# More landing places for gathered expert rows, lent by an idle weight ring

## The edit

Rows of experts may also land in the weight ring. From slot 64 (the third unit) on, u rows go round 14 places: 8 in ring places 0 to 3 and their own 6; v rows have 8 in ring places 4 to 7 and their own 6. In layer 1 (from slot 160) u has its own 6 and 8 in ring places 6 to 9, v its own 6 and 12 in ring places 0 to 5. Each place has its own semaphore, and a gather waits until the row that held its place was used. Before the first row into the ring GpSimd waits for the query projections (`unit_done`, `U_KV`), and before v slot 170 for all weights. The weights of the output projection of layer 1, which use ring places 4 to 7, are asked for only after the last v row of layer 0 has been used. The diagonal weights keep their 6 places.

```diff
+RING_ROWS = UNIT // D
...
+def in_ring(*slots):
+    return tuple(ROWS + RING_ROWS * s + i for s in slots for i in range(RING_ROWS))
...
+OWN_PLACES = tuple(range(ROWS))
+RING_FROM, LAYER_1 = 2 * SLOTS, 5 * SLOTS
+U_TURNS = ((0, OWN_PLACES), (RING_FROM, in_ring(0, 1, 2, 3) + OWN_PLACES), (LAYER_1, OWN_PLACES + in_ring(6, 7, 8, 9)))
+V_TURNS = ((0, OWN_PLACES), (RING_FROM, in_ring(4, 5, 6, 7) + OWN_PLACES),
+           (LAYER_1, OWN_PLACES + in_ring(0, 1, 2, 3, 4, 5)))
+
+V_LATE = LAYER_1 + ROWS + 2 * RING_ROWS
+
+
+class Places:
+
+
+    def __init__(self, turns):
+        self.of, self.count, self.last = [], [], []
+        times, holder = collections.Counter(), {}
+        for n in range(UNITS * SLOTS):
+            first, turn = [t for t in turns if t[0] <= n][-1]
+            p = turn[(n - first) % len(turn)]
+            self.of.append(p)
+            self.last.append(holder.get(p))
+            holder[p] = n
+            times[p] += 1
+            self.count.append(times[p])
+        self.used = sorted(times)
...
+        def row_at(own, p):
+            if p < ROWS:
+                return own[:, p, :]
+            slot, i = divmod(p - ROWS, RING_ROWS)
+            return ring[:, slot, i * D:(i + 1) * D]
...
-            sp.wait_ge(dots, 5 * SLOTS)
-            for u in range(U_WQ, U_O1 + 4):
+
+            sp.wait_ge(dots, LAYER_1)
+            for u in range(U_WQ, U_O1):
+                load(u)
+            sp.wait_ge(v_used, LAYER_1)
+            for u in range(U_O1, U_O1 + 4):
                 load(u)
...
                 for k in range(first, first + GROUP):
                     n = part(u, k)
-                    if n >= ROWS:
-
-                        pool.wait_ge(dots, n - ROWS + 1)
-                    rows(tables_u[layer], B.u_rows, u_in, u, k)
+                    if n == RING_FROM:
+
+                        pool.wait_ge(unit_done, U_KV)
+                    if u_places.last[n] is not None:
+                        pool.wait_ge(dots, u_places.last[n] + 1)
+                    rows(tables_u[layer], B.u_rows, u_places.of[n], u_in, u, k)
...
-                    if n >= ROWS:
-
-                        pool.wait_ge(v_used, n - ROWS + 1)
-                    rows(tables_v[layer], B.v_rows, v_in, u, k)
+                    if n == V_LATE:
+                        pool.wait_ge(unit_done, N_UNITS)
+                    if v_places.last[n] is not None:
+                        pool.wait_ge(v_used, v_places.last[n] + 1)
+                    rows(tables_v[layer], B.v_rows, v_places.of[n], v_in, u, k)
...
-                pe.wait_ge(v_in[n % ROWS], 16 * (n // ROWS + 1))
+                pe.wait_ge(v_in[v_places.of[n]], 16 * v_places.count[n])
...
-                row = B.v_rows[:, n % ROWS, :]
+                row = row_at(B.v_rows, v_places.of[n])
...
-                    dve.wait_ge(u_in[n % ROWS], 16 * (n // ROWS + 1))
-                    r = B.u_rows[:, n % ROWS, :]
+                    dve.wait_ge(u_in[u_places.of[n]], 16 * u_places.count[n])
+                    r = row_at(B.u_rows, u_places.of[n])
```

More of the change, by code:

```diff
@@ L10 @@
+import collections
 from contextlib import ExitStack
@@ L222, in build @@
         w_in = [sem(f"w_in{i}") for i in range(RING)]
-        u_in = [sem(f"u_in{i}") for i in range(ROWS)]
-        v_in = [sem(f"v_in{i}") for i in range(ROWS)]
+        u_places, v_places = Places(U_TURNS), Places(V_TURNS)
+        u_in = {p: sem(f"u_in{p}") for p in u_places.used}
+        v_in = {p: sem(f"v_in{p}") for p in v_places.used}
         unit_done = sem("unit_done")
@@ L381, in _, with rows @@
             pool.memset(B.att[:], 0.0).then_inc(att_clear, 1)
-            def rows(table, to, arrived, u, k):
-                n = part(u, k)
+            def rows(table, own_rows, place, arrived, u, k):
                 pool.indirect_dma_start(
-                    to[:, n % ROWS, :], None, table,
-                    bass.IndirectOffsetOnAxis(ap=B.expert[:, u, k:k + 1], axis=0)).then_inc(
-                    arrived[n % ROWS], 16)
+                    row_at(own_rows, place), None, table,
+                    bass.IndirectOffsetOnAxis(ap=B.expert[:, u, k:k + 1], axis=0)).then_inc(arrived[place], 16)
             def gather_up(layer, g):
```

## What the kernel has to compute

```python
def _peer(h, w_pq, sub_keys, u_tab, v_tab):
    ...
    def block(args):
        xb, ib, gb = args
        a = jnp.einsum('td,thkd->thk', xb.astype(F32), u_tab[ib].astype(F32))
        w = gb * jax.nn.gelu(a, approximate=False)
        return jnp.einsum('thk,thkd->td', w, v_tab[ib].astype(F32))
...
for l in range(DEPTH):
    mix = _hgrn2(...) if l < N_A_LAYERS else _swa_sink(...)
    h = _layernorm(DN_ALPHA * h + mix, ...)
    h = _layernorm(DN_ALPHA * h + _peer(h, ...), ...)
```

## Baseline

| | before |
|---|---|
| runs, us | 859.08, 859.5, 878.28 |
| median, us | 859.5 |
| the profiled execution's own time, us | 867.05 |
| its span, slowest core, us | 864.9 |
| spans of the 8 cores, us | 848.7 to 864.9 |
| VectorE, TensorE, GpSimd busy | 58%, 66%, 43% of the span |
| gathers (software queue) | 202.02 MB, 71.5% of the 16 DMA engines' span |
| all DMA, mean over the span | 297 GB/s |

### Profiler output for the unedited kernel

How to read it: one execution, slowest core, us unless ns; L and a number is a source line. 1 busy time by engine, 2 the same in 40 slices (tenths; PEclk the granted TensorE clock), 3 DMA queues, 4 the chain that set the end, 5 groups by cost and what they waited for, 6 DMA issues and landing times.

```text
span 864.9 us, 8138 instructions; the slowest of 8 cores (848.7 to 864.9 us)
## 1 busy us (share of the span) xinstructions
PE 572.7 (66%) x2824; PEld 314.2 (36%) x2824; DVE 503.1 (58%) x1351; ACT 104.3 (12%) x224; POOL 370.6 (43%) x413
## 2 busy tenths in 40 slices
PE   7999999359769778766776766654235488504233
PEld 5988958226335444222222222221002156301000
DVE  2997537187665586447774487544654422557434
ACT  3332211030100010000100001000100122210000
POOL 2100001435646656555666556455564300256650
PEclk9999999669889989998889899899555679955555
DMA  8998337949999999999999999999999899799995
GB/s 289 332 337 288 113 115 253 321 120 313 321 304 288 329 323 334 330 312 316 324 325 318 327 326 323 317 337 328 329 296 331 271 352 318 230 361 298 326 330 193
DMA packets 65640, 257.20 MB, mean 297 GB/s; under 512 B 7312, under 2 KB 7456, under 8 KB 60608
## 3 DMA queue, kind: packets, MB, share of 16 engines
q0 software_dynamic: 55648, 202.02, 71.5%
q1 hardware_dynamic: 9952, 54.66, 18.5%
HBM read 256.52 MB, written 0.13 MB: 297 GB/s over the span
## 4 chain that ended last, share of the span: by engine, by line
DMA 43%; PE 25%; DVE 15%; issue 9%; POOL 5%; ACT 1%; another core or an unknown queue 1%; SPq 1%; POOLq 0%; DVEq 0%
DMA v_rows<-v_dram,expert 23%; DMA u_rows<-u_dram,expert 18%; PE ps L736 7%; PE ps L430 3%; POOL v_rows L385 3%; DVE u_rows L1378 3%; PE ps L443 3%; POOL u_rows L385 2%; PE ps L740 2%; DMA raw<-stream_dram 2%; DVE tmp L1109 2%; PE ps L501 1%; PE ps L685 1%; DVE lo L275 1%
## 5 line engine op out<-in xcount | busy, mean ns | idle before, releaser
L1378 DVE SCALAR_TENSOR_TENSOR u_rows<-u_rows,ps 128x1024 f32<-128x1024 f32 x192 | 232.4, 1220 | 217.7 <-DMA u_rows<-u_dram,expert 166.9
L736 PE MATMUL ps<-v_rows,weight 128*128 128x512 f32 x512 | 271.5, 680 | 122.7 <-DVE weight L1391 56.3
L385 POOL DMA_INDIRECT u_rows<-u_dram,expert x192 | 180.9, 942 | 221.1 <-DVE expert L1348 134.8
L385 POOL DMA_INDIRECT v_rows<-v_dram,expert x192 | 180.6, 941 | 185.3 <-PE ps L736 104.1
L736 PEld LDWEIGHTS ps<-v_rows,weight 128*128 128x128 f32 x512 | 104.7, 216 | 282.3 <-issue 183.7
L740 PE MATMUL ps<-v_rows,weight 128*32 128x256 f32 x512 | 63.3, 601 | 130.1 <-DVE weight L1391 46.8
L740 PEld LDWEIGHTS ps<-v_rows,weight 128*32 128x32 f32 x512 | 14.7, 139 | 177.9 <-DMA v_rows<-v_dram,expert 102.0
L976 ACT ACTIVATE gelu<-dot 128x2 f32<-128x2 f32 x96 | 19.4, 203 | 468.4 <-DVE u_rows L1378 344.1
L430 PE MATMUL ps<-xT_t,raw 128*128 128x160 f32 (+1 forms) x288 | 42.9, 309 | 0.0
L430 PEld LDWEIGHTS ps<-xT_t,raw 128*128 128x128 f32 x288 | 41.1, 190 | 1.2 <-issue 0.2
L1391 DVE TENSOR_SCALAR weight<-ident,gelu,gate 128x128 f32<-128x128 f32 x128 | 39.3, 357 | 0.0
(11 more groups left out here) (293 smaller groups left out, 600.8 us busy)
## 6 DMA issues: line engine op xcount, KB each, us to landing
raw<-stream_dram SPq DMA_DIRECT2D x45, 1024.0 KB, 18.3
u_rows<-u_dram,expert POOLq DMA_INDIRECT x192
v_rows<-v_dram,expert POOLq DMA_INDIRECT x192
ln_par<-ln_dram SPq DMA_DIRECT2D x4, 512.0 KB, 12.8
keys_t<-keys_dram SPq DMA_DIRECT2D x2, 1024.0 KB, 11.7
xT_t<-xT_dram SPq DMA_DIRECT2D x4, 256.0 KB, 7.1
raw<-stream_dram SPq DMA_DIRECT2D x2, 512.0 KB, 6.4
ln_par_b<-ln_b_dram SPq DMA_DIRECT2D x4, 256.0 KB, 15.3
```

The lines of the kernel that those rows point to most:

```text
L385: pool.indirect_dma_start(to[:, n % ROWS, :], None, table, bass.IndirectOffsetOnAxis(ap=B.expert[:, u, k:k + 1], axis=0)).then_inc(arrived ...
L736: last = pe.matmul(acc[:, f], B.weight[:, n % ROWS, :], row[:, f], start=first, stop=end, skip_group_check=True)
L1378: dve.scalar_tensor_tensor(r, r, 1.0, h, ALU.mult, ALU.mult, accum_out=B.dot[:, u, k:k + 1]).then_inc(dots, 1)
```

## Timing with the edit

Run time went up by 1.5%.

| | before | with the change |
|---|---|---|
| median, us | 860.79 | 876.42 |
| ratio (95% interval) | | 1.015 (1.010 to 1.020) |
| the profiled execution's own time, us | 867.05 | 879.75 |
| its span, slowest core, us | 864.9 (core 3) | 877.7 (core 1) |
| spans of the 8 cores, us | 848.7 to 864.9, mean 857.4 | 849.9 to 877.7, mean 860.3 |

The kernel became 1.5% slower; that is clear of noise, but whether it is 2% is not decided. The median of before here includes a run made beside the change. The ratio compares fast runs alone; the two medians, each with one run in a slower state, would give 1.018. The last two lines are read from the instructions of all eight cores, in one profiled execution of each kernel. The mean span grew by 2.9 us, the slowest by 12.8; core 1 alone, the slowest with the change, grew by 15.4 us (862.3 to 877.7).

What follows compares the result with a forecast made beforehand. The prediction took the DMA, not the number of waiting rows, as the bound. Gains of 4 us (units 2 to 4), 4 us (end of layer 0) and 1 us (layer 1) made 9 us: 850.5 us, 8 times in 10 between 838 and 862.

Steps and rivals of the forecast that it cites:

- Idle DMA in units 2 to 4, 4 us back: Layer 0, 350 to 680 us: about 7.5 us of idle DMA, of which rows queued earlier take back half, 4 us.
- The end of layer 0, 4 us earlier: Last v row of layer 0 queued some 20 us earlier, output projection's weights behind it: rows end perhaps 4 us sooner.
- Layer 1, a stall bridged, 1 us: Layer 1, DMA nearly at the plain rate: a stall of the dots behind the second head's choice is bridged, 1 us.
- The rival: From 350 to 697 us, 28 gathers crowd: 320 falls to 300 GB/s, 23 us more, about 882 us; slower 0.07.

## Afterwards

### Why the prediction was wrong

It forecast 850.5 us, 9 us faster, with 838 to 862 as the range; the kernel took 876.4 us, 1.5% more than before. The bound was named rightly: the DMA is full where the change acts, and no byte goes away. Of the three gains that were added on top, the first two turned into a loss, and the third came out on the mean of the cores but not on the slowest, which sets the time. The main cause of the measured time is what happened on that core, core 1, whose span grew by 15.4 us: 7.9 us because layer 0 ended late, and 7.5 us in layer 1, where the rows of the second head were asked for so late that the DMA ran short and the last rows landed in a bunch.

**Idle DMA in units 2 to 4, 4 us back.** The prediction took the idle share of the 16 DMA engines for room that more queued rows could use. A part of it was used: from 350 to 640 us the share rose from 0.98 to 0.99 and the rate from 323 to 327 GB/s on the mean of the cores, about 1 MB or 3 us of DMA work. But the last dot of layer 0 came 4.7 us later (681.4 against 676.7 us on the mean of the cores). A row is usable only when all 16 engines have delivered their part: before, the first and the last part of a gather were 10 to 12 us apart at the end of the layer, and with 28 places 20 to 29 us. The Trainium skill says the same in "DMA: Bandwidth & Descriptors", section "Why a DMA increments its semaphore by 16 and not by 1": the engines of one DMA finish independently, and only the full count means that all data has landed. The trace agrees, with the 10 and 29 us above. In the middle of the layer a row took 39 us from issue to landing instead of 17. The faster engines ran ahead with parts of later rows, while the last one sets when a row is there: with the ring in layer 0 alone, 15 of the 16 parts of the layer's last row were there by 683.5 us on one core, and the last came at 699.7. When the fifth unit alone went back to 12 places, the spread fell to 8 to 11 us. Why the last dot then came later than before, and not at the same time, is not shown.

**The end of layer 0, 4 us earlier.** The prediction had the rows of layer 0 end sooner because the last v row would be queued some 20 us earlier. It was asked for 24 us earlier, and the last v product still came 2.5 us later (686.2 against 683.7 us). An issue ahead of time didn't bring the row sooner, because the queue before it was no shorter. The stream of layer 1's weights, which starts when the last dot is done, started 4.3 us later, and layer 1's first experts came 4.0 us later. The DMA was meanwhile only 0.33 busy from 680 to 700 us on the slowest core. Late parts of rows were the path there, not the idle engines: with the weights asked for as soon as their ring places were free, the hole was filled, and the last dot came 22 us later still (707.4 against 685.5 us with the change on the same chip). The likely reason is that the late engine had to carry its share of the weights too. The same page of the Trainium skill, in "Queues, rings and completion order", says that each engine takes turns between the queues that have work for it; the 22 us agree with that. The new order of the output projection's weights cost nothing that could be measured: alone it gave a ratio of 1.000 (0.996 to 1.003).

**Layer 1, a stall bridged, 1 us.** On the mean of the cores this came true: from its first row asked for to the end, layer 1 took 117.9 us instead of 119.0, and on core 0 a stretch with the DMA 0.63 busy became one of 1.00. The step failed in that it took this for every core. On cores 1 and 3, the two slowest with the change, layer 1 took 7.5 and 9.3 us more. With 14 and 18 places GpSimd asks for all 30 rows that it may ask for of the first head within 35 us, and must then wait for the second head's experts, which are chosen under that queue. On one die of the chip this choice, counted from the first head's first experts to the second head's, took 49.3 us instead of 35.0 (on the other 24.9 instead of 25.6). Most of this is hidden, since before the second head's rows had to wait for a place anyway, until 45.2 to 50.1 us after the first rows on the four cores of that die. With the change they were asked for after 45.6 and 47.4 us on two of the cores, but after 51.4 and 52.8 us on cores 3 and 1. On core 1 that is 15.5 us later on the clock (806.6 against 791.2 us); the DMA was 0.70 busy from 800 to 820 us, where it had been 1.00, and 11.46 us of VectorE's work were left after 860 us.

Two comparisons on one other chip bear this out. There the change cost 1.9%, and the same kernel with the ring in units 3 and 4 alone 0.3%; core 1 was the slowest core of both, layer 1's first experts came at the same time on it (760.0 and 760.5 us), and the whole 12.3 us between the ends (883.2 and 870.9 us) arose in layer 1: GpSimd stood still for 15.36 us, then the rows landed in a bunch and left VectorE 16.11 us of work after 860 us. And with the weights asked for early and the same places in layer 1, core 1 asked for the second head's rows 42.4 us after the first ones instead of 51.3, and its layer 1 took 114.5 us instead of 122.7. A longer choice alone is not enough: with the ring coming in only with the second head the choice took 36.4 us, with the ring in layer 1 alone on the same chip 49.1 us, the second head's rows were asked for 49.7 and 49.1 us after the first, and both kernels took 1.004 of before.

**The rival.** The prediction's way to slower, a DMA rate that falls to 300 GB/s under 28 random gathers, did not happen: 321 to 326 GB/s from 400 to 550 us on core 1 with the change against 321 to 323 before. (From 350 to 697 us the slowest core moved 111 MB before, not the 107 of the sum; its 23 us hold.) That the rival's 882 us lies near the measured time is chance: the loss came from order and lateness, not from the rate.

What stays open: the ring in layer 0 alone cost 0.2%, the ring in layer 1 alone 0.2 and 0.4%, which is less than the 1.5 and 1.9% of both, and they were timed on other chips than the whole change. The reason for the difference is only argued: the time is that of the slowest core, a longer choice costs only where it passes the old wait for a place, and on the two chips where the change was timed, the delayed die, the one with the long choice, also held a core that ended layer 0 far behind, its last dot 14 and 20 us after the last one on the other die (694.0 and 680.0 us, 701.5 and 681.5 us); where layer 1's ring was timed alone this was 3 us each time (682.9 and 679.9 us, 694.5 and 691.4 us). No run had layer 0 of before and the ring in layer 1 on a chip where the change was timed. Also open is what delays the signals on that die. On the slowest core TensorE's last product ended at 761.6 us by the profile, whose ends are modelled, and ScalarE went on at 782.4. The recording may have a part in it: in every trace the delayed die is the one that lacks a quarter to a half of the arrival marks, and on this core no update of an engine's semaphore is recorded from 760 to 790 us, though VectorE and ScalarE worked from 782 us on. Each time of the change is that of an execution whose cores were recorded, so none shows what the change costs without.

### What to carry to other kernels

When the DMA engines are full, more landing places don't bring rows sooner: ask whether the rate can rise, not whether the queue can grow. A long queue let the engines drift apart here (20 to 29 us within one gather instead of 10 to 12) and puts every later request behind it, so try it short before a point where other work waits for the last row. For a choice whose result feeds the same queue, compare when the next rows are asked for, and not how long the choice takes: a longer choice costs only what it adds to the wait for a place. And add up the gains on the core that will be slowest, since a gain on the mean of the cores is not one of the time. A busy share below 1.00 of 16 engines can be the engines that are ahead waiting for the last one, which is no room to be filled.

### What had not been expected of the hardware

- The parts of one gather drift apart as far as the places let them: 10 to 12 us between the first and the last of 16 arrival marks with 12 places, 20 to 36 us (medians of a core) with 28, grown over some 200 us and taken back within one unit of 32 slots.
- At one total rate (331 GB/s against 327 on core 4 from 560 to 640 us) a gather took 39.2 us to land instead of 17.2. The DMA issues of that core and stretch, first with the change (operation, count, median us to landing), then before:

```profile
v_rows<-v_dram,expert POOLq DMA_INDIRECT x12, 39.2
```

```profile
v_rows<-v_dram,expert POOLq DMA_INDIRECT x27, 17.2
```

- On one die of each chip the choice in layer 1 took 32 to 36 us with 12 places during the first head and 44 to 49 us with more, and on the other 25 to 26 us with either. With more places and all weights there before the first gather it took 31.5 us. The die with the long choice was in every trace the one with the thin record, so these times may belong to recorded executions.
